# A decoder step with three experts' weights on chip instead of two, and a restructured first mixer

## What was changed

The scratch memory keeps its size (21,184 columns) and is laid out so that its upper 12,288 columns can hold a third set of gate, up and down. Each set counts its gate/up landings and its down landings in a semaphore of its own; gate/up of an expert are asked for before the down of the expert ahead of it. TensorE's choice between two sets becomes one between three. Because the scratch is taken, the first states and the second mixer's tables are asked for behind the expert stage instead of ahead of it, and the first three of the second mixer's weight blocks go into one set's slots as soon as that is read. In the first mixer the sample's convolution moves from GpSimd to VectorE, block by block of channels with the gates in between; the a and g products alternate; all heads of a prompt block are handled in one batch of softmax steps; and the prompt's output projection no longer waits for the sample's attention.

```diff
-        SCR = 21184
+        LOW, SETS = 8896, 3
+        SCR = LOW + 3 * 4096
...
+        gu_landed, dn_landed = ([[sem(f"{n}_landed{l}_{s}") for s in range(SETS)] for l in range(2)] for n in ("gu", "dn"))
+        def e_slot(s):
+            return ring[:, s, :] if s < RING else scratch[:, LOW + (s - RING) * 4096:LOW + (s - RING + 1) * 4096]
...
             def experts(l):
-                expert_loads(l, 0, first=True)
+                first_experts(l)
                 sp.wait_ge(S["plan_ready"], l + 1)
-                with sp.Fori(1, N_EXP // 2) as i:
-                    expert_loads(l, i * 2)
+                gate_up_loads(l, 0, SETS, 1)
+                with sp.Fori(1, N_EXP // SETS) as i:
+                    for r in range(SETS):
+                        gate_up_loads(l, (r + 1) % SETS, i * SETS + (r + 1), i + (r + 1) // SETS)
+                        down_load(l, r, i * SETS + r, i)
+                down_load(l, 0, N_EXP - 1, N_EXP // SETS)
...
+            def gate_up_loads(l, some, e, nth):
+                expert = sp.value_load(list_i[0:1, bass.ds(e, 1)], min_val=0, max_val=N_EXP - 1)
+                chunks = chunks_until(e - SETS)
+                sp.wait_ge(gu_landed[l][some], nth * 32)
+                sp.wait_ge(L[l]["gu_full"], chunks)
+                for j in range(2):
+                    ask(l, some, j, expert)
...
-            def by_side(side, products):
-                with pe.If(side == 0):
-                    products(0)
-                with pe.If(side == 1):
-                    products(3)
+            def by_set(some, products):
+                for n in range(SETS):
+                    with pe.If(some == n):
+                        products(n)
...
-            for j in range(CONV_W):
-                pool.tensor_tensor(taps[j % 2], us[:, :, :, j:j + DEC_T], weight[:, :, :, :, j].broadcast_to([P, CC, DEC_B, DEC_T]), ALU.mult).then_inc(S["conv_step_s"], 1)
...
-                pool.tensor_tensor(sums_s, taps[j % 2], other, ALU.add).then_inc(S["conv_step_s"], 1)
...
+            for c in range(CC):
+                sums_s = acc[:, c, N_PROMPT:].rearrange("p (b t) -> p b t", b=DEC_B)
+                for j in range(CONV_W):
+                    if (c, j) in GATE_AT:
+                        gated(GATE_AT.index((c, j)) + 1)
+                    for ext, out in ((up[:, c, j:j + N_PROMPT], acc[:, c, 0:N_PROMPT]), (us[:, c, :, j:j + DEC_T], sums_s)):
+                        if j == 0:
+                            ins = dve.tensor_scalar(out, ext, cwT[:, c, 0:1], cwT[:, c, CONV_W:CONV_W + 1], ALU.mult, ALU.add)
+                        else:
+                            dve.wait_ge(S["conv_step"], n - 1)
+                            ins = dve.scalar_tensor_tensor(out, ext, cwT[:, c, j:j + 1], out, ALU.mult, ALU.add)
+                        ins.then_inc(S["conv_step"], 1)
+                        n += 1
...
-            for n, name in enumerate(("a", "g")):
-                w_arrived(pe, 0, n)
-                for c in range(CC):
-                    ins = feature_major((name, c), w_block(0, n), c * P)
...
+            for c in range(CC):
+                for n, name in enumerate(("a", "g")):
+                    w_arrived(pe, 0, n)
+                    ins = feature_major((name, c), w_block(0, n), c * P)
...
-            for it in range(9):
...
+            scores_of(0)
+            turn_keys(0)
+            scores_of(1)
+            scores_sample(0)
+            turn_keys(1)
+            turn_w(0)
+            values_of(0)
+            scores_sample(1)
+            values_sample(0)
...
+            values_sample(3)
...
-                if i == 0:
-                    pe.wait_ge(S["ao_done"], 1)
...
             for n in range(2):
                 w_arrived(pe, 0, 5 + n)
-                w = w_block(0, 5 + n)
                 for t in range(2):
...
-                split_sum(("out0", n, 2), mixT, lambda k: w[:, k, :], KD)
+            pe.wait_ge(S["ao_done"], 1)
...
+            for n in range(2):
+                split_sum(("out0", n, 2), mixT, lambda k: w_block(0, 5 + n)[:, k, :], KD)
...
-            pool.wait_ge(S["x_done"], 3)
+            experts_pool(pool, 0)
+            for t in range(3):
+                pool.wait_ge(S[f"yy_in{t}"], 32)
+            set_landed(pool, 0, 2)
             for j in range(S0_RING):
                 load_state(j)
-            experts_pool(pool, 0)
```

More of the change, by code:

```diff
@@ L286, in plan_mixer_a @@
[L286 to L293, removed]
+            for n, name in enumerate([("xT0", t, i) for t in range(3) for i in range(2)] + [("cw",), ("st", 0), ("st", 1)]
+                                     + [(name, c) for c in range(CC) for name in "ag"]):
+                plan(name, n % 8)
@@ new lines, in plan_mixer_a, with keys @@
+            for n, name in enumerate([("qkv", n, t) for t in range(2) for n in range(2)] + [("qkv", "qk", 2), ("qkv", 2, 0), ("qkv", 2, 1)]):
+                plan(name, 1 + n)
+            for n, name in enumerate([("qkT", n, t) for t in range(3) for n in range(2)] + [("qkv", 2, 2), ("uo", 0), ("uo", 1)]
+                                     + [("cvt", t) for t in range(3)]):
+                plan(name, n % 8)
+            def keys(g, banks):
+                for i, b in enumerate(banks):
+                    plan(("kpT", g, i), b)
@@ new lines, in plan_mixer_a @@
+            for q in range(2):
+                plan(("S", 0, q), 4 + q)
+            keys(0, (6, 7, 6, 7))
+            for q in range(4):
+                plan(("S", 1, q), q)
+            plan(("SS", 0), 6)
+            keys(1, (7, 4, 5, 7))
+            plan(("wT", 0, 0), 4)
+            plan(("O", 0), 5)
+            plan(("SS", 1), 7)
+            plan(("wTs", 0), 6)
+            plan(("AO", 0), 0)
+            keys(2, (1, 2, 3, 1))
+            plan(("wT", 1, 0), 4)
+            plan(("wT", 1, 1), 6)
@@ new lines, in plan_mixer_a @@
+            plan(("O", 1), 5)
+            plan(("SS", 2), 2)
+            plan(("wTs", 1), 7)
+            keys(3, (3, 1, 4, 3))
+            plan(("SS", 3), 6)
+            plan(("wTs", 2), 7)
+            plan(("AO", 1), 2)
+            plan(("wTs", 3), 7)
+            for name, b in ((("att", 0), 1), (("att", 1), 3), (("cT", 0), 4), (("cT", 1), 5), (("cT", 2), 4),
+                            (("out0", 0, 0), 6), (("out0", 0, 1), 7), (("out0", 1, 0), 0), (("out0", 1, 1), 5),
+                            (("aoT", 0), 1), (("aoT", 1), 3), (("out0", 0, 2), 4), (("out0", 1, 2), 2)):
+                plan(name, b)
@@ L375, in build @@
             last_job[1, 3 * h + 2] = ("gg", h, 3)
+        for n in range(2):
+            last_job[0, 5 + n] = ("out0", n, 2)
         loads, landed_at, last_in_slot = {}, [0] * RING, [{}, {}]
-        for l, (count, first) in enumerate(((7, 5), (16, 2))):
+        for l, (count, first) in enumerate(((7, 5), (16, 3))):
             for n in range(count):
@@ new lines, in first_experts @@
+            def first_experts(l):
+                for s in ((0, 1, 2, 6, 7, 8, 3, 4, 5), (1, 2, 6, 7, 8, 0, 3, 4, 5))[l]:
+                    if s < RING:
+                        await_full(sp, last_in_slot[l][s])
+                    if l == 0 and s == A_OUT:
+                        sp.wait_ge(S["u_out"], 16 * 9)
+                    if s == RING:
+                        if l == 0:
+                            await_full(sp, ("cT", 2))
+                            await_full(sp, ("aoT", 1))
+                        else:
+                            for i in range(S0_RING):
+                                sp.wait_ge(s0_out[i], 16 * len(range(i, H * DEC_B, S0_RING)))
+                            sp.wait_ge(S["S2_out"], 16 * H)
+                            await_full(sp, ("oT", H - 1, 3))
+                    ask(l, s // 3, s % 3, expert_at(s // 3))
@@ L564, in _ @@
                 sp.dma_start(o["conv_sample"][0, b, HIST - DEC_T:HIST, :], uo[8 * b:8 * b + 8, 1, :]).then_inc(S["u_out"], 16)
[L565 to L569, removed]
-                load_pages(g + 2)
+            for i in range(4):
+                await_full(sp, ("kpT", 0, i))
+            load_keys(2)
+            for i in range(4):
+                await_full(sp, ("kpT", 1, i))
+            load_keys(3)
+            await_full(sp, ("kpT", 2, 0))
+            load_values(2)
+            await_full(sp, ("AO", 0))
+            load_values(3)
             experts(0)
@@ L599, in _ @@
             experts(1)
-            for s in range(RING):
-                sp.wait_ge(e_landed[1][s], 16 * N_EXP // 2)
+            for some in range(SETS):
+                set_landed(sp, 1, some)
             sp.wait_ge(S["stored"], 16 * 3)
@@ L894, in _ @@
             act.activation(lam2, rr, ACT.Exp).then_inc(S["lam_exp"], 1)
+            for i in range(2):
+                await_full(act, ("st", i))
+                act.activation(us[:, :, 4 * i:4 * i + 4, 0:HIST],
```

(184 more changed lines are left out.)

514 lines of the change are left out of this document (200 added, 314 removed).

## The program it belongs to

```python
def layer0_mixer(x):                       # w_in: 1024 x 2560
    q, k, v, a, g = split(x @ w_in)        # 4 heads, two softmax maps each, rotary on a quarter
    w = softmax(q1 k1) - lam * softmax(q2 k2)   # prompt: causal 256; sample: 256 paged keys + own 8
    att = rms_norm(w @ v) * subln
    u = a * sigmoid(g)                     # 512 channels
    c = silu(layer_norm(depthwise_conv31(concat(past, u)) + cb))
    return concat(att, c) @ w_out

def moe(x):                                # 16 experts, each token takes 2
    for e in range(16):
        y += gates[:, e] * ((silu(x @ wg[e]) * (x @ wu[e])) @ wd[e])   # 1024x512, 1024x512, 512x1024

x = LN(alpha * x + mixer(x)); x = LN(alpha * x + moe(x))               # for both layers
```

## Where the time went without the edit

| | before |
|---|---|
| median of 3 runs | 1361.93 us |
| profiled execution | 1363.6 us, span 1361.8 us, granted clock 0.873 |
| TensorE busy | 1076.8 us (79%) |
| VectorE busy | 432.8 us (32%) |
| ScalarE / GpSimd busy | 188.0 / 196.1 us |
| DMA moved | 324.96 MB, mean 239 GB/s |
| shares of the chain that ended last | TensorE 58%, DMA 21%, VectorE 14%, issue 3% |

### Profiler output for the unedited kernel

The page is one execution under the profiler, slowest core; times in us unless marked ns, Lnnn a source line. Parts: engine busy times, 40 slices in busy tenths (PEclk is TensorE's granted clock), DMA queues, the critical chain, the costliest instruction groups (busy, mean ns, idle before and its releaser), DMA issues.

```text
span 1361.8 us, 13556 instructions
## 1 busy us (share of the span) xinstructions
PE 1076.8 (79%) x4580; PEld 513.6 (38%) x4581; DVE 432.8 (32%) x865; ACT 188.0 (14%) x380; POOL 196.1 (14%) x316
## 2 busy tenths in 40 slices
PE   5995665954977697956999999988991897779790
PEld 4642433442322232314465554634451332223230
DVE  0399544262111111125253434323135111111116
ACT  1011323011111111110111211101010111111110
POOL 1296010012100001000120303020002110001000
PEclk8997666966988899986999999988995898889895
DMA  9601362162999998985392937554322589999953
GB/s 341 257 1 45 124 241 98 62 250 69 379 379 388 372 381 358 401 292 175 106 317 71 305 143 252 196 185 170 120 101 109 216 358 395 384 395 373 402 213 120
DMA packets 81930, 324.96 MB, mean 239 GB/s; under 512 B 8679, under 2 KB 17575, under 8 KB 73557
## 3 DMA queue, kind: packets, MB, share of 16 engines
q1 hardware_dynamic: 59469, 259.69, 49.2%
q0 software_dynamic: 16800, 47.96, 10.2%
q10 hardware_dynamic: 5616, 16.71, 3.5%
HBM read 301.04 MB, written 35.23 MB: 247 GB/s over the span
## 4 chain that ended last, share of the span: by engine, by line
PE 58%; DMA 21%; DVE 14%; issue 3%; SPq 1%; ACT 1%; POOL 1%; ACTq 0%; POOLq 0%; DVEq 0%
DMA ring<-in_w_e_up_dram 15%; PE ps L1607 15%; PE ps L1692 12%; PE ps L1631 6%; DVE scratch L1341 6%; PE ps L2012 4%; PE ps L1912 3%; PE ps L1730 2%; PE ps L1876 2%; DMA scratch<-in_state_ret_dram 2%; DMA ring<-in_w_in_a_dram 1%; DMA out_ret_sample_dram<-scratch 1%; PE ps L1934 1%; PE ps L1923 1%; PE ps L1592 1%
## 5 line engine op out<-in xcount | busy, mean ns | idle before, releaser
L1607 PE MATMUL ps<-ring,scratch 128*64 128x512 f32 x1216 | 292.4, 636 | 84.4 <-DMA ring<-in_w_e_up_dram 78.1
L1607 PEld LDWEIGHTS ps<-ring,scratch 128*64 128x64 f32 x1216 | 100.1, 146 | 248.2 <-issue 247.4
L1692 PE MATMUL ps<-xT,ring 128*128 128x320 f32 x640 | 181.7, 444 | 4.0 <-DMA ring<-in_w_in_a_dram 3.2
L1248 DVE SCALAR_TENSOR_TENSOR scratch<-scratch,ps 64x512 f32<-64x512 f32 x38 | 28.4, 747 | 390.0 <-ACT scratch L823 390.0
L1692 PEld LDWEIGHTS ps<-xT,ring 128*128 128x128 f32 x640 | 123.4, 195 | 62.9 <-issue 16.5
L1631 PE MATMUL ps<-ring,scratch 128*64 128x512 f32 x608 | 138.2, 595 | 2.4 <-ACT scratch L827 2.4
L1341 DVE SCALAR_TENSOR_TENSOR scratch<-scratch 128x256 f32<-128x256 f32 x120 | 75.6, 707 | 0.0
L1631 PEld LDWEIGHTS ps<-ring,scratch 128*64 128x64 f32 x608 | 44.9, 137 | 78.3 <-issue 76.4
L823 ACT ACTIVATE scratch<-ps 64x512 f32<-64x512 f32 x38 | 22.4, 591 | 351.0 <-PE ps L1607 351.0
L1497 DVE SCALAR_TENSOR_TENSOR scratch<-scratch,ps 128x512 f32<-128x512 f32 x64 | 44.0, 687 | 73.0 <-PE ps L1934 65.9
L649 POOL DMA_INDIRECT y_rows<-scratch x20 | 20.2, 1011 | 267.2 <-DVE scratch L1254 267.2
(11 more groups left out here) (323 smaller groups left out, 1030.5 us busy)
## 6 DMA issues: line engine op xcount, KB each, us to landing
ring<-in_w_e_gate_dram SPq DMA_DIRECT2D x32, 2048.0 KB, 12.1
ring<-in_w_e_up_dram SPq DMA_DIRECT2D x32, 2048.0 KB, 17.2
ring<-in_w_e_down_dram SPq DMA_DIRECT2D x32, 2048.0 KB, 10.0
scratch<-in_state_ret_dram POOLq DMA_DIRECT2D x32, 512.0 KB, 6.6
ring<-in_w_in_c_dram SPq DMA_DIRECT2D x8, 2048.0 KB, 14.5
out_ret_sample_dram<-scratch POOLq DMA_DIRECT2D x32, 512.0 KB, 6.5
ring<-in_w_in_a_dram SPq DMA_DIRECT2D x5, 2048.0 KB, 21.6
ring<-in_w_in_c_dram SPq DMA_DIRECT2D x8, 1024.0 KB, 7.8
```

The source lines that it names most:

```text
L1248: dve.scalar_tensor_tensor(hid[HALF[hf], :], sg[HALF[hf], :], tabf[HALF[hf], bass.ds(i, 1), 2], ps[HALF[hf], B_GU + hf, :], ALU.mult, ALU. ...
L1607: ins = pe.matmul(ps[HALF[hf if j else 1 - hf], B_GU + hf, :], xgT[:, k, HALF[hf]], ring[:, slot + j, k * D_FF:(k + 1) * D_FF], start=k == ...
L1692: ins = pe.matmul(bank(j)[:, 0:TOK], w[:, k, k0:k0 + P], xT[:, k, :], start=k == 0, stop=k == KD - 1)
```

## Measured

The edit saved 8.7% of the run time.

The changed kernel takes 1242.72 us (median of 4 runs, 1241.18 to 1243.63) against 1361.24 us for the kernel before in the same comparison: a ratio of 0.9126, 95% interval 0.9109 to 0.9144.

The account below looks back on a forecast made before the run. The prediction took DMA as the limit in the expert stages and TensorE's waits as the saving in the first mixer: 1362 - 33 (expert stages) - 45 (first mixer) = 1284 us, range 1256 to 1312.

Parts of the forecast that it names:

- The second mixer: Second mixer: the later states and tables should arrive under its first products and cost nothing.
- All three terms of the gain: Whole kernel: 33 us in both expert stages; in the first mixer, 13.1 us at the convolution and 32 us in attention.
- The expert stages: Both expert stages: with a third set the last weights land one expert earlier, 16.4 us a layer, 33 us in both.
- the DMA is the limit: Both expert stages: transfers, 0.95 busy at 383 and 384 GB/s, set the time; an expert's 6.29 MB takes 16.4 us.
- TensorE's own work doesn't undercut that: Expert stages: TensorE, busy 185.73 us of 225, leaves room for the saving of 16.4 us a layer.
- The convolution: First mixer: VectorE does all taps, no shorter than before but starting some 25 us earlier; 13.1 us comes off.
- The sum had 73 us for them: First mixer, VectorE alone: 124 prompt taps take 48 us and 124 sample taps, at an estimated 200 ns, 25 us.
- only TensorE's wait of 13.1 us could come off: First mixer: TensorE has q, k, v products meanwhile, so only its 13.1 us wait before turning the convolution is saved.
- The attention: First mixer: batching heads and interleaving the sample's steps removes most of TensorE's idle third, an estimated 32 us.

## Afterwards

### Why the prediction was wrong

It named the right places and the right side, 78 us faster where 118.5 were measured. The second mixer and the ends cost nothing more, as forecast. All three terms of the gain were too small. The figures by stage below are of the two profiled executions, which are 121.8 us apart.

**The expert stages: 33 us forecast, 60.1 measured (31.6 and 28.5).** The forecast took the transfers as the limit, at a fixed 383 GB/s, and let a third set save the transfer of one expert in each stage, 16.4 us. The step that failed is "the DMA is the limit", at that rate. It was the mean of a stage in which transfers mostly ran at over 400 GB/s (416 from 360 to 380 us, 420 from 460 to 480) and about once in 35 us nearly dry, 174 GB/s in one stretch of 5 us, because the request queue stood before a wait for a down product while the memory for the next expert's gate and up was free. The limit was the order and number of the requests. With two sets and the old order put back, the products take 269.4 and 271.6 us at 385 GB/s, nearly as before the change (272.8 and 271.5); with two sets and gate/up asked for ahead of down, 256.2 and 260.8 at about 400 (415 in the first stage, from 310 to 480 us, behind a dry spell near its start); with the third set, but empty at the start, 250.8 and 250.7 at 422; with the third set filled, 241.2 and 243.0. By these runs the new order, left out of the sum, is worth 12.0 us in a stage and the third set 16.4. That this is just the figure of the forecast is luck, for the mechanism is another: 8.7 us of it come from the weights that stand ready, where the forecast had all 16.4, and 7.7 from the requests that a third set lets go out earlier. The 1.7 us a stage that are left, between the kernel before and the old order put back, no run takes apart. "TensorE's own work doesn't undercut that" holds only just: it is busy 224 of 241 us now in the first stage, against 231 of 273.

The Trainium skill (HBM Reference, Specifications) says that a core that streams alone gets about 425 GB/s, bounded by its DMA engines. The trace after agrees, with 422; a stage mean of 383 therefore had room in it.

**The convolution: 13.1 us forecast, 24.2 measured.** The forecast let VectorE do the taps of prompt and sample in no less time than before but start some 25 us earlier, once GpSimd no longer works beside it. The tap's two prices, 790 ns beside GpSimd's work and 385 without, were read rightly, and the convolution's end did move from 138.2 to 110.8 us. With 62 products of GpSimd put beside the taps, it ends at 136.6 us though it starts as early, TensorE waits 23.1 us for it and the kernel takes 1265.5 us. So the earlier start (31.1 instead of 59.7 us) is not enough: it is because GpSimd's half is gone that VectorE does twice the taps in nearly the same time, 79.7 us instead of 78.5. The sum had 73 us for them and called that no shorter than before; it was too few, as it took a sample's tap at 200 ns: two taps of both lengths cost 2 x 312 ns, which beside the prompt's 385 leaves an estimated 239.

The Trainium skill (GPSIMD Engine Reference, Architecture) says that GpSimd and VectorE share ports to the on-chip memory. The 527 against 294 ns of a tap, with and without GpSimd's products beside it, agree with it, though the run doesn't show which port.

What failed is the step that only TensorE's wait of 13.1 us could come off. The wait is a gap between two times, and both moved: TensorE itself came to this point 10.4 us earlier (its transposes ahead of the convolution's began at 113.3 instead of 123.7 us). By the two traces 3.6 us of that are an earlier start of the q, k, v products (55.4 instead of 58.9 us). Another 4.8 us are waits for the rotation of q and k on GpSimd, which stood behind GpSimd's half of the convolution. The other 2.0 us are the 24 transposes of the rotated q and k, busy 2.5 us instead of 4.5, at a granted clock of 1.00 where the stretch around them had 0.68.

**The attention: 32 us forecast, 40.9 measured, less 3.5 in what follows.** The forecast let most of TensorE's idle third between the convolution and the output projection go. The sum counted this idle time and not the clock, and that is its failed step. TensorE's idle time in the stretch fell from 37.0 to 16.6 us, by 20.4, less than the forecast. Its busy time for the same matmuls fell as much, from 66.7 to 46.2 us, since it was granted a clock of 0.85 instead of 0.65: 16 transposes of the keys take 2.0 us at a granted clock of 1.00 (2.4 GHz) and 3.7 at 0.50 (1.2 GHz). With the heads still in one batch, but the sample's steps no longer between them, the stretch is 83.8 us at a clock of 0.74, so the interleaving is worth 21.0 us of the 40.9; the other 19.9 no run takes apart. The 3.5 us come after it, and no term held them. The prompt's 64 products of the output projection take 29.9 us instead of 28.0, as they begin at a clock of 0.50 where they had 1.00, behind a stretch in which TensorE had waited 4.8 us for VectorE; and the sample's eight transposes, with a short wait, now stand for 1.5 us between them and the sample's products.

The main cause of the whole is thus waits that let TensorE and the transfers stand. About half of the gain lies in the expert stages: the requests come earlier (24 us, from 540.9 to 517.0 us of products in both stages with two sets) and a third set is there (33 us, from 517.0 to 484.2). The other half lies in the first mixer (61.6 us): 24.2 end with the convolution and 40.9 with the attention, less the 3.5.

### What to carry to other kernels

A transfer rate averaged over a stage is not the limit of the transfers: look at it in stretches of a few us, and where it dips, look at what the next request was waiting for; requests whose memory is free belong ahead of one that must wait for a product. A wait between two engines isn't the most that can be gained when both sides move. Price the idle time of TensorE that goes away twice: once as idle time, and once by the clock at which the work around it then runs (here 20.4 us of idle time went, and 20.5 us of busy time with it).

### What the runs showed of the hardware

The same matmuls took 66.7 us of busy time in a stretch with 37.0 us of idle time (clock 0.65), 54.5 with 29.3 (0.74) and 46.2 with 16.6 (0.85). VectorE's two-input taps, of 256 and 64 columns in turn, were 1.8 times as long beside GpSimd's two-input products (527 against 294 ns), and GpSimd's products of 256 columns took 932 ns there. Requests of 2 MB land later when more of them are under way (a down block in the ring 29.6 us after its request in the median instead of 10.0) while the rate is higher, 422 instead of 383 GB/s.
